# The last expert block runs outside the loop, with the first weight's buffers for its third weight

## The diff under test

The loop now ends before the last block (`b < last`), and the last block's instructions stand behind it. Its third weight is converted again, into the buffers of the first weight (`end_h`, `end_l`), once the last up product is done; its hidden rows are split into `xh` and `xl` instead of `hh` and `hl`; and its two output halves are summed in `pa` and `pb`, and copied and stored one by one. The transposes of its hidden rows stand between the two halves of the down product of the block before. The 40 warm-up transposes, and the gather and the transposes of the block behind the last, are gone. In layer 0 the rows of the block before the last are copied after four of the first eight value-weight conversions.

```diff
+    end_h, end_l = (x[0][:, :, :].rearrange("p (k a) n -> p k (a n)", a=2) for x in (wh, wl))
+    end_out = (pa, pb)
...
-            with pool.Fori(1, MBLK + 1) as b:
-                with pool.If(b <= last + 1):
+            with pool.Fori(1, MBLK) as b:
+                with pool.If(b <= last):
...
             with pe.Fori(1, MBLK) as b:
-                with pe.If(b <= last):
+                with pe.If(b < last):
...
+            up(last, NE - 1)
+            hidden_transposes(last - 1)
+            gate(last, NE - 1)
+            e_before = expert_of(pe, last - 1)
+            down(last - 1, e_before, (0,))
             hidden_transposes(last)
-            idle_transposes(pe, G, pa[:, 0:P], 40)
-            down(last, NE - 1)
+            down(last - 1, e_before, (1,))
+            pe.wait_ge(w2_low_end, 1)
+            pe.wait_ge(hl_ok, last + 1 + ONE)
+            for half in range(2):
+                product(end_out[half][:, :], xh, xl, end_h, end_l, HK, slice(half * 512, (half + 1) * 512)).then_inc(y_end, 1)
...
             with act.Fori(1, MBLK) as b:
-                with act.If(b <= last):
+                with act.If(b < last):
...
-            hidden_high(last)
+            silu(last)
+            hidden_high(last - 1)
+            act.wait_ge(raw_ready[2], NE * 16 + ONE)
+            for half in range(2):
+                act.activation(end_h[:, halves(2, half), :], raw[2][:, halves(2, half), :], ACT.Copy).then_inc(w2_high_end, 1)
+            act.wait_ge(hid_ps, last + 1 + ONE)
+            act.activation(xh[:, 0:HK, :], ph[:, :, :], ACT.Copy).then_inc(hh_ok, 1)
             if R.next is None:
-                rows(last)
+                rows_before(last)
+
+            def last_rows():
+                act.wait_ge(stored, last * 16 + 16 + ONE)
+                for half in range(2):
+                    cols = slice(half * 512, half * 512 + 512)
+                    act.wait_ge(y_end, half + 1)
+                    act.activation(ys[:, cols], end_out[half][:, :], ACT.Copy).then_inc(ys_end, 1)
+                    act.wait_ge(ys_end, half + 1)
+                    act.dma_start(A["s_ys"][bass.ds(last * P, P), cols], ys[:, cols]).then_inc(stored, 16)
+
+            if R.next is None:
+                last_rows()
             else:
...
                     if half == 0:
-                        act.wait_ge(lo_ok[2], NE + ONE)
+                        act.wait_ge(w2_low_end, 1)
                     for k in range(DK):
+                        if half == 0 and k == 4:
+                            rows_before(last)
                         act.activation(R.next.high[:, half, k], raw[half][:, k], ACT.Copy, scale=G.gcol[:, GAIN_KV, k:k + 1])\
                             .then_inc(R.next.high_ok, 1)

                 next_high(0)
-                rows(last)
+                last_rows()
                 next_high(1)
...
-            hidden_low(last)
+            hidden_low(last - 1)
+            for half in range(2):
+                k = halves(2, half)
+                dve.wait_ge(w2_high_end, half + 1)
+                op = dve.tensor_tensor(end_l[:, k, :], raw[2][:, k, :], end_h[:, k, :].bitcast(F32), ALU.subtract)
+                if half == 0:
+                    hidden(last)
+            op.then_inc(w2_low_end, 1)
+            dve.wait_ge(hh_ok, last + 1 + ONE)
+            dve.tensor_tensor(xl[:, 0:HK, :], ph[:, :, :], xh[:, 0:HK, :].bitcast(F32), ALU.subtract).then_inc(hl_ok, 1)
```

More of the change, by code:

```diff
@@ L850, in stage_experts @@
          "silu", "hidden", "hidden_transposed", "hidden_high", "hidden_low", "w2_product", "rows", "stored"))
-    passed_end = S(f"{tag}_passed_end")
+    passed_end, w2_high_end, w2_low_end, y_end, ys_end = (S(f"{tag}_{n}") for n in (
+        "passed_end", "w2_high_end", "w2_low_end", "w2_product_end", "rows_end"))
     c = Ctx(nc, tag + "_")
@@ L934, in _, with product @@
             begin(pe, xt_ps, a_ok, b_ok, hid_ps, y_ok)
-            def product(out, lh, ll, m, k0, k1, cols):
-                terms = [(k, a, b) for k in range(k0, k1) for a, b in ((lh, wh), (lh, wl), (ll, wh))]
+            def product(out, lh, ll, rh, rl, k1, cols):
+                terms = [(k, a, b) for k in range(k1) for a, b in ((lh, rh), (lh, rl), (ll, rh))]
                 for n, (k, a, b) in enumerate(terms):
-                    mm = pe.matmul(out, a[:, k, :], b[m][:, k, cols], start=(n == 0), stop=(n == len(terms) - 1))
+                    mm = pe.matmul(out, a[:, k, :], b[:, k, cols], start=(n == 0), stop=(n == len(terms) - 1))
                 return mm
@@ L953, in up @@
                 pe.wait_ge(silu_ok, b + ONE)
-                product(pa[:, :], xh, xl, 0, 0, DK, slice(0, DE)).then_inc(a_ok, 1)
+                product(pa[:, :], xh, xl, wh[0], wl[0], DK, slice(0, DE)).then_inc(a_ok, 1)
             def gate(b, e):
@@ L958, in gate @@
                 pe.wait_ge(hid_ok, b + ONE)
-                product(pb[:, :], xh, xl, 1, 0, DK, slice(0, DE)).then_inc(b_ok, 1)
+                product(pb[:, :], xh, xl, wh[1], wl[1], DK, slice(0, DE)).then_inc(b_ok, 1)
             def hidden_transposes(b):
@@ L966, in hidden_transposes, with down @@
                 mm.then_inc(hid_ps, 1)
[L968 to L974, removed]
+            def down(b, e, halves=(0, 1)):
+                if 0 in halves:
+                    pe.wait_ge(lo_ok[2], e + 1 + ONE)
+                    pe.wait_ge(hl_ok, b + 1 + ONE)
+                    pe.wait_ge(ys_ok, b + ONE)
+                for half in halves:
+                    mm = product(py[:, half, :], hh, hl, wh[2], wl[2], HK, slice(half * 512, (half + 1) * 512))
+                if 1 in halves:
+                    mm.then_inc(y_ok, 1)
             idle_transposes(pe, G, py[:, 0, 0:P], 34)
@@ L998, in _ @@
             begin(act, hi_ok[2], silu_ok, hh_ok, xh_ok, ys_ok, stored)
+            act.sem_inc(stored, 16)
             def high(m, e, used, count):
@@ L1021, in hidden_high, with rows_before @@
                 act.activation(hh[:, :, :], ph[:, :, :], ACT.Copy).then_inc(hh_ok, 1)
-            def rows(b):
-                act.wait_ge(y_ok, b + 1 + ONE)
+            def rows_before(b):
+                act.wait_ge(y_ok, b + ONE)
                 act.wait_ge(stored, b * 16 + ONE)
                 act.activation(ys[:, :], py[:, :, :].rearrange("p a n -> p (a n)"), ACT.Copy).then_inc(ys_ok, 1)
-                act.wait_ge(ys_ok, b + 1 + ONE)
-                act.dma_start(A["s_ys"][bass.ds(b * P, P), :], ys[:, :]).then_inc(stored, 16)
+                act.wait_ge(ys_ok, b + ONE)
+                act.dma_start(A["s_ys"][bass.ds((b - 1) * P, P), :], ys[:, :]).then_inc(stored, 16)
             x_high(0)
@@ L1048, in _ @@
                         high(1, after, b_ok, b + 1)
-                    rows(b - 1)
+                    rows_before(b)
                     with act.If(e > before):
                         high(2, e, y_ok, b)
-            hidden_high(last)
-            if R.next is None:
-                rows(last)
+            silu(last)
[5 more added lines that the diff above has]
+            act.activation(xh[:, 0:HK, :], ph[:, :, :], ACT.Copy).then_inc(hh_ok, 1)
+            if R.next is None:
+                rows_before(last)
[9 more added lines that the diff above has]
+                last_rows()
             else:
@@ L1064, in _ @@
                 next_high(0)
-                rows(last)
+                last_rows()
                 next_high(1)
-            act.wait_ge(stored, last * 16 + 16 + ONE)
+            act.wait_ge(stored, last * 16 + 48 + ONE)
             act.sem_inc(passed_end, 1)
@@ L1107, in _ @@
             with dve.Fori(1, MBLK) as b:
-                with dve.If(b <= last):
+                with dve.If(b < last):
                     before, e, after = (expert_of(dve, b + n) for n in (-1, 0, 1))
```

## What the kernel has to compute

```python
def routed_expert_ffn(t, expert, gate, w1, w3, w2):
    ...
    t_pad = jnp.concatenate([t, jnp.zeros((1, d), t.dtype)], axis=0)
    xs = t_pad[slot_tok].reshape(n_blocks, EXPERT_BLOCK, d)

    def expert_block(args):
        xb, e = args
        return (jax.nn.silu(xb @ w1[e]) * (xb @ w3[e])) @ w2[e]

    ys = lax.map(expert_block, (xs, block_expert)).reshape(n_slots, d)
    ys = ys * slot_gate[:, None].astype(ys.dtype)
    return jnp.zeros((n_tok + 1, d), t.dtype).at[slot_tok].add(ys)[:n_tok]
```

## The kernel as it stood

| what | value |
|---|---|
| time, median of 3 (lowest to highest) | 2405.59 us (2405.21 to 2406.9) |
| time of the profiled execution, its span | 2403.79 us, 2402.0 us |
| PE busy | 2242.5 us, 93% |
| DVE busy | 1271.4 us, 53% |
| ACT busy | 995.8 us, 41% |
| granted TensorE clock, mean | 0.966 |

### Profiler output for the unedited kernel

How to read it: one execution, slowest core, us unless ns; L and a number is a source line. 1 busy time by engine, 2 the same in 40 slices (tenths; PEclk the granted TensorE clock), 3 DMA queues, 4 the chain that set the end, 5 groups by cost and what they waited for, 6 DMA issues and landing times. The chain is left out here.

```text
span 2402.0 us, 36101 instructions
## 1 busy us (share of the span) xinstructions
PE 2242.5 (93%) x12484; PEld 1982.5 (83%) x12485; DVE 1271.4 (53%) x2049; ACT 995.8 (41%) x1587; POOL 306.5 (13%) x226
## 2 busy tenths in 40 slices
PE   7999999699999997999999999997996999999991
PEld 7999988578888886879999999996885888888870
DVE  4434452655557744427555555543655545476545
ACT  5111122345557643212444434346443445465542
POOL 0000000001111101113222222213000001011103
PEclk9999999799999998999999999998997999999995
DMA  5011121558759884541343343446425467788566
GB/s 186 27 53 53 44 104 44 190 187 299 298 213 395 331 295 137 185 156 69 127 105 95 110 126 119 120 108 226 176 76 210 181 247 261 281 307 308 205 210 240
DMA packets 212378, 426.61 MB, mean 178 GB/s; under 512 B 34864, under 2 KB 87856, under 8 KB 208944
## 3 DMA queue, kind: packets, MB, share of 16 engines
q1 hardware_dynamic: 191360, 349.90, 41.7%
q0 software_dynamic: 12704, 46.14, 5.6%
q10 hardware_dynamic: 8208, 29.13, 3.0%
HBM read 350.15 MB, written 85.48 MB: 181 GB/s over the span
## 5 line engine op out<-in xcount | busy, mean ns | idle before, releaser
L1080 DVE TENSOR_TENSOR raw_low_w<-raw_w,raw_high_w 128x2048 fp32r<-128x2048 f32 x128 | 287.2, 2285 | 25.4 <-ACT raw_high_w L1006 25.4
L1679 PE MATMUL hd_pj<-lb_xh,lr_wh 128*128 128x384 f32 (+1 forms) x768 | 270.8, 353 | 3.7 <-PEq L1337 3.5
L1679 PE MATMUL hd_pj<-lb_xh,lr_wl 128*128 128x384 f32 (+1 forms) x768 | 252.5, 329 | 0.0
L1679 PE MATMUL hd_pj<-lb_xl,lr_wh 128*128 128x384 f32 (+1 forms) x768 | 252.5, 329 | 0.0
L1006 ACT ACTIVATE raw_high_w<-raw_w 128x2048 fp32r<-128x2048 f32 x120 | 223.1, 1911 | 25.8 <-DMA raw_w<-in_expert_w 25.8
L1080 DVE TENSOR_TENSOR e_wl_w<-raw_w,e_wh_w 128x2048 fp32r<-128x2048 f32 x64 | 143.8, 2289 | 163.2 <-ACT e_wh_w L1006 163.2
L229 PE MATMUL cv_pp<-lx_xh,lx_wh 128*128 128x384 f32 (+1 forms) x576 | 189.4, 329 | 3.0 <-DVE lx_wl L420 3.0
L229 PE MATMUL cv_pp<-lx_xh,lx_wl 128*128 128x384 f32 (+1 forms) x576 | 188.5, 327 | 0.0
L229 PE MATMUL cv_pp<-lx_xl,lx_wh 128*128 128x384 f32 (+1 forms) x576 | 188.4, 327 | 0.0
L940 PE MATMUL e_py<-e_wh_w,e_hh 128*128 128x512 f32 x416 | 167.8, 403 | 7.8 <-issue 6.8
L940 PE MATMUL e_pa<-raw_high_w,e_xh 128*128 128x512 f32 x416 | 163.6, 393 | 9.3 <-DVE e_xl L1090 8.4
(11 more groups left out here) (286 smaller groups left out, 4692.8 us busy)
## 6 DMA issues: line engine op xcount, KB each, us to landing
raw_w<-in_expert_w SPq DMA_DIRECT2D x96, 2048.0 KB, 11.8
s_ys<-e_ys ACTq DMA_DIRECT2D x52, 512.0 KB, 6.2
s_ys<-e_zero SPq DMA_DIRECT2D x32, 512.0 KB
lr_wr<-in_w_heads SPq DMA_DIRECT2D x32, 512.0 KB, 5.6
mg_og<-s_og SPq DMA_DIRECT2D x24, 520.0 KB, 4.5
h<-in_conv_w_in_t SPq DMA_DIRECT2D x7, 1536.0 KB, 6.5
s_og<-hd_ob SPq DMA_DIRECT2D x16, 520.0 KB, 5.8
hd_vb<-out_o_v SPq DMA_DIRECT2D x16, 512.0 KB, 7.1
```

The source lines that it names most:

```text
L1080: op = dve.tensor_tensor(wl[m][:, k, :], raw[m][:, k, :], wh[m][:, k, :].bitcast(F32), ALU.subtract)
L1679: mm = pe.matmul(pj[x % 2][:, 0:cn], w[:, q % 2, k, :], v[:, k, c0:c0 + cn], start=(k == 0 and m == 0), stop=(k == DK - 1 and m == 2))
```

## Expected

TensorE was taken to bound the kernel up to the loop's end, then a chain of hand-offs. Gains of 6.4 and 11.3 us gave 17.7 with fast store landing, 12.7 with slow; taking 15 gave 2390.5 us, range 2385 to 2397.

## Measured

The edit saved 0.85% of the run time.

The changed kernel took 2384.08 us in the median of 4 runs (2381.04 to 2384.85), against 2405.4 us before (median of 4, 2400.6 to 2406.9): ratio 0.9915, interval 0.990 to 0.993, which is 20.4 us less (16.8 to 24.1). The profiled execution took 2383.66 us.

What follows compares the result with a forecast made beforehand.

Steps and rivals of the forecast that it cites:

- The step that failed: End of both layers: the last rows wait for the previous store, 6.2 us, cutting gains to about 3.8 and 8.9 us.
- two limits: Gain from both layers' ends together: 17.7 us if the previous store lands fast, 12.7 if slow; 15 was taken.
- A term wrong in both directions: Second-last product, both layers: ends about 1.7 us later, from empty turns moved ahead, transposes added (0.65), eight dropped (1.3), margin.
- the 5.5 us that the forecast gave it: Last product to its copy, both layers: 5.85 us before, of which 0.35 was put to the hand-off both copies have.
- The opposite case: Pause before the last block drops the clock: 0.2 us on each of 96 matmuls, 19 us per layer, 2429 us; slower: 0.03.

## Afterwards

### Why the direction was right and the size too small

The forecast was 2390.5 us, 15 less, with a range of 2385 to 2397; measured were 2384.08, 20.4 less. It was right that the last product would follow the one before it without a gap in both layers: TensorE had no idle time there. It was wrong in how much that saves. Below, the end of a stage is the stretch from the copy of the third-last block's rows to the issue of the last store: before 32.45 us in layer 0 and 37.42 in layer 1, after 27.43 and 24.35, so 5.02 and 13.07 us less.

**The main cause** is the early split of the last block's third weight in layer 1: 8.36 of the 18.09 us that the two ends give. Before, the last block's third weight was split only after the product before had released its buffers. In layer 1, where the last block is the first of its expert, TensorE stood still for 5.44 us and then ran half of the product slowly. The change splits it during the last block's up and gate products. With the change made and only the third weight's buffers put back, layer 1's end grew by 8.36 of the 13.07 us that the change takes from it, and the kernel took 2394.49 us, 9.8 us less than the kernel before where the whole change gave 20.4. With only the hidden rows' buffers put back it grew by 1.85 us, with only the sums' banks put back by 1.61. If these three add, which no run tests, 1.25 us are left for what was not tried singly: the eight transposes and the 40 warm-up transposes left out, and a last copy and store of half the size, among others. In layer 0 the last block shares its expert with the block before, so its third weight was already split; there the hidden rows' buffers (2.77 us when put back alone) and the sums' banks (1.67) make 4.44 of the 5.02 us, if they add. The warm-up transposes, which held TensorE for 4.53 us there, were not taken out alone.

**The step that failed.** The rows of the last two blocks go through one buffer, so the last copy has to wait until the store before it has landed. The forecast's sum had two limits, 17.7 us if that store lands fast, 12.7 if it lands in 6.2 us, the page's median for such stores (by the forecast's own times the second is 3.7 and 9.3 us, so 13.0); I took 15 between them. That deduction of 2.7 us had no counterpart, and it is the largest single part of the miss. In layer 1 the store landed 2.66 us after its issue and was done before the last sum was; in layer 0 the value-weight conversions of 2.56 us covered it. The page's median is of stores inside the loop, where weight loads run too; the one that mattered ran at the end of the stage. That the loads make the difference was not tried. But the trace of the kernel before already had the price: its own store of the second-last block landed in 2.6 us, in layer 0 (DMA issues over 914 to 924 us) and in layer 1 (over 2330 to 2336 us), while the stores of layer 0 together took from 2.6 to 10.6 us:

```profile
s_ys<-e_ys ACTq DMA_DIRECT2D x1, 512.0 KB, 2.6
...
s_ys<-e_ys ACTq DMA_DIRECT2D x1, 512.0 KB, 2.6
...
DMA to landing us min/median/max: 2.6/6.2/10.6
```

The Trainium skill, "DMA: Bandwidth & Descriptors", "Anatomy of one DMA", gives about 2.0 us plus the bytes at 436 GB/s for a DMA of another path (GpSimd's); that would be an estimated 3.2 us for 512 KB, and the trace's 2.66 us is nearer to it than to the median.

**A term wrong in both directions.** The second-last product was to end 1.7 us later than in the old order, in both layers (the terms named add to 1.1, the rest was margin). By the start of its last matmul it was 0.50 us later in layer 1 (17.73 us against 17.23 from the third-last block's copy) and 3.62 later in layer 0 (20.80 against 17.18). The difference is the empty turns. I did not see that the layers have different numbers of blocks, 25 and 27 by the stores in the trace, so 8 and 6 empty turns precede the last block. They stop TensorE for 2.15 and 0.64 us, and in layer 0 the clock then fell for eight matmuls, 1.6 us. With the turns taken out of the changed kernel its ends shrank by another 4.03 and 0.95 us. In layer 0 this took 1.9 us from the gain, in layer 1 it gave 1.2; that the two nearly cancel is luck.

**What was left out.** The last rows are copied and stored by halves, so the last copy is 0.60 us instead of 1.02 and the store follows 0.43 us sooner in each layer. And behind layer 1 the gather's first sum comes 1.0 us sooner after the last store's issue (9.74 against 10.73 us); 0.6 of it is that a store of half the size lands in 2.0 us, not 2.6. Last, the final copy came about 0.1 us sooner in each layer than the 5.5 us that the forecast gave it behind the product before. With these: 17.7 - 1.9 + 1.2 + 0.9 + 1.0 + 0.2 = 19.1 us, which is what the ends of the two stages show (19.05). The remaining 1.25 us of the profiled pair are not explained; the rest of the kernel moves by that much from run to run.

**The opposite case** was half real. The fall of the clock behind the pause did happen in layer 0, but for eight matmuls and not for 96. And the empty turns were not what the kernel before mainly paid for: taking all of them out of it gave 2.6 us (6.2 less to 1.0 more), since other waits end right behind them.

### What to carry to other kernels

When a loop's last turn leaves a tail, list what each late step waits for; if it is a buffer whose reader is the product just before, look for one that has already been read for the last time (here the first weight's). Price a transfer by the stretch in which it will run, from a row of that stretch, not by the median of a loop full of other traffic. And where the number of turns depends on data, count it for each stage: turns that do nothing still cost their sequencer time ahead of whatever follows the loop.

### What the runs showed of the hardware

An empty turn costs TensorE about 0.75 us, and the first five or so leave no pause: 8 turns left one of 2.15 to 2.21 us, 7 one of 1.36 to 1.43 (before the change, layer 0), 6 one of 0.64 to 0.71, and 5 none that shows (before the change, layer 1). I read this as its sequencer working through the first turns while matmuls already handed over still run; the profile does not show the sequencer itself. The Trainium skill, "Advanced Engine Details and Errata", "Engine Queue Depths", gives 64 entries for TensorE and 8 for ScalarE; no run tests these depths. The trace agrees in kind: before the change 7 turns in layer 0 cost ScalarE about 4.2 us (it stood idle 5.27 us, and 1.09 with the turns taken out), where TensorE lost 1.43.

The granted clock did not answer alike to the same pause. Over 901 to 905 us (PE busy, PEld, DVE, ACT, POOL, then the granted clock, DMA share, GB/s) first the changed kernel, then the one with only the third weight's buffers put back, both behind 2.15 us of idleness, which ended at 899.96 and 900.81 us:

```profile
901.00:905.00 4.00, 4.00 (x12) 3.16 (x11) 3.33 (x2) 2.43 (x2) 0.00 (x0) 0.58 1.04 276
```

```profile
901.00:905.00 4.00, 4.00 (x18) 3.29 (x18) 2.48 (x2) 3.29 (x2) 0.00 (x0) 1.00 1.04 270
```

At 0.58 it was mostly at 1.2 GHz, with 12 matmuls in 4 us; at 1.00 it stayed at 2.4 GHz, with 18. Three of the four traces with such a pause show the fall (0.57 to 0.60 in this stretch), one does not (1.00 from 905 to 909 us too), and neither the pause of 1.43 us before the change nor those of 0.64 to 0.71 us in layer 1 brought one. Without the fall the last product of layer 0 started 1.60 us sooner behind the third-last block's copy (19.43 against 21.03 us), and the end was 1.28 us shorter; that is why this end looks shorter with the third weight's buffers put back. What decides whether the clock falls is not shown.
